# Second feed-forward block of a hybrid trunk by seven half-block products in four lots

**Profile.** The page is one execution under the profiler, slowest core; times in us unless marked ns, Lnnn a source line. Parts: engine busy times, 40 slices in busy tenths (PEclk is TensorE's granted clock), DMA queues, the critical chain, the costliest instruction groups (busy, mean ns, idle before and its releaser), DMA issues.

```text
span 2409.3 us, 43404 instructions
## 1 busy us (share of the span) xinstructions
PE 2353.9 (98%) x18393; PEld 2232.7 (93%) x18393; DVE 1571.2 (65%) x2156; ACT 914.9 (38%) x1297; POOL 454.9 (19%) x566
## 2 busy tenths in 40 slices
PE   8999999999999999999999999999999999999998
PEld 7999999999899999999999999989555599999998
DVE  7956955677655444458956957832788876666654
ACT  5533534443433222235533533234444433222222
POOL 0201200123001101001201230001212113444442
PEclk9999999999989999999999999999999999999999
DMA  4333334332115535333333352322544557889974
GB/s 132 106 102 88 101 97 136 87 83 80 51 53 152 159 103 153 103 104 99 98 112 88 112 99 75 88 79 59 158 157 158 169 157 226 295 294 300 299 236 169
DMA packets 445917, 326.20 MB, mean 135 GB/s; under 512 B 15993, under 2 KB 393125, under 8 KB 445581
## 3 DMA queue, kind: packets, MB, share of 16 engines
q1 hardware_dynamic: 425624, 273.33, 38.8%
q0 software_dynamic: 13232, 42.10, 4.9%
q10 hardware_dynamic: 6896, 8.44, 1.0%
HBM read 278.95 MB, written 44.99 MB: 134 GB/s over the span
## 4 chain that ended last, share of the span: by engine, by line
PE 85%; DVE 8%; DMA 3%; ACT 2%; issue 2%; SPq 0%; POOL 0%; DVEq 0%; ACTq 0%; POOLq 0%
PE ps L2606 56%; PE ps L2699 16%; PE ps L3237 3%; DMA m_c_ring<-in_state_mlstm_C 2%; PE ps L3029 2%; DVE m_qcs L2369 1%; PE ps L2842 1%; PE ps L3163 1%; PE ps L3209 1%; PE ps L2901 1%; DMA m_w_raw<-in_ffn_w_gate 1%; DVE m_rstd L1580 1%; DVE m_acc L2369 1%; PE ps L3150 0%; DVE m_w_lo L1565 0%
## 5 line engine op out<-in xcount | busy, mean ns | idle before, releaser
L2606 PE MATMUL ps<-m_n_hi,m_w_hi 128*128 128x260 f32 x2432 | 494.5, 285 | 6.0 <-DVE m_w_lo L1565 5.3
L2606 PE MATMUL ps<-m_n_hi,m_w_lo 128*128 128x260 f32 x2432 | 491.0, 284 | 0.0
L2606 PE MATMUL ps<-m_n_lo,m_w_hi 128*128 128x260 f32 x2432 | 490.3, 283 | 0.0
L1565 DVE TENSOR_TENSOR m_w_lo<-m_w_raw,m_w_hi 128x1024 fp32r<-128x1024 f32 (+1 forms) x226 | 305.6, 1352 | 255.6 <-ACT m_w_hi L837 159.7
L2606 PEld LDWEIGHTS ps<-m_n_hi,m_w_hi 128*128 128x128 f32 x2432 | 376.3, 189 | 9.3 <-issue 5.9
L2606 PEld LDWEIGHTS ps<-m_n_hi,m_w_lo 128*128 128x128 f32 x2432 | 376.0, 189 | 0.0
L2606 PEld LDWEIGHTS ps<-m_n_lo,m_w_hi 128*128 128x128 f32 x2432 | 375.3, 189 | 0.0
L837 ACT ACTIVATE m_w_hi<-m_w_raw 128x1024 fp32r<-128x1024 f32 (+1 forms) x194 | 213.9, 1103 | 189.5 <-PE ps L2606 183.4
L2606 PE MATMUL ps<-m_fh_hi,m_w_lo 128*128 128x260 f32 x1056 | 212.7, 283 | 0.0
L2606 PE MATMUL ps<-m_fh_hi,m_w_hi 128*128 128x260 f32 x1056 | 212.6, 283 | 0.1
L2606 PE MATMUL ps<-m_fh_lo,m_w_hi 128*128 128x260 f32 x1056 | 212.2, 282 | 0.0
(11 more groups left out here) (514 smaller groups left out, 4601.0 us busy)
## 6 DMA issues: line engine op xcount, KB each, us to landing
m_w_raw<-in_ffn_w_down SPq DMA_DIRECT2D x64, 704.0 KB, 4.6
m_c_ring<-in_state_mlstm_C SPq DMA_DIRECT2D x128, 256.0 KB, 3.8
m_u_ring<-in_state_mlstm_C SPq DMA_DIRECT2D x128, 256.0 KB, 6.0
out_C_s<-m_u_ring POOLq DMA_DIRECT2D x128, 256.0 KB, 5.6
m_w_raw<-in_ffn_w_gate SPq DMA_DIRECT2D x47, 512.0 KB, 5.0
m_w_raw<-in_ffn_w_up SPq DMA_DIRECT2D x47, 512.0 KB, 4.9
m_w_raw<-in_ev_w_in SPq DMA_DIRECT2D x32, 512.0 KB, 4.1
m_w_raw<-in_ml_w_in SPq DMA_DIRECT2D x32, 512.0 KB, 4.0
```

Of the source, the lines that this page charges most:

```text
L1565: v.tensor_tensor(w_lo[:, j % 2, 0:kt * P], w_raw[:, j % 2, 0:kt * P], w_hi[:, j % 2, 0:kt * P].bitcast(F32), ALU.subtract).then_inc(S("w_ ...
L2606: last = mm(out[:, t, :], w[:, j % 2, c], r[:, k0 + k, t * HT:(t + 1) * HT], start=start and k == 0 and n == 0, stop=stop and k == kt - 1 ...
```

**Starting point.**

| what | value |
|---|---|
| device time, median of 3 (lowest, highest) | 2403.82 us (2401.61, 2406.86) |
| the profiled execution: its own time, its span | 2411.09 us, 2409.3 us |
| mean granted TensorE clock | 0.993 |
| PE busy in the span | 2353.9 us (98%) |
| DVE busy in the span | 1571.2 us (65%) |
| chain that ended last: PE, DVE, DMA | 85%, 8%, 3% |
| stage 1, 723 to 1105 us: PE busy, DVE busy, ACT busy, POOL busy | 382.00, 185.80, 111.18, 39.65 us |
| stage 2, blocks of its first lot, 1131 to 1223 us: PE busy, DVE busy | 92.00, 81.17 us |
| stage 2, its first down units, 1223 to 1287 us: PE busy, DVE busy | 64.00, 26.97 us |
| one addition of a down result to x (DVE, 128x520) | 700 ns |
| one low part of a lot of weight quarters (DVE, 128x1536) | 1749 ns |

**Computes.**

```python
D_MODEL, D_FF, DEPTH = 1024, 2816, 2

def rmsnorm(x, g):
    xf = x.astype(jnp.float32)
    y = xf * lax.rsqrt(jnp.mean(xf * xf, axis=-1, keepdims=True) + EPS)
    return (y * g.astype(jnp.float32)).astype(x.dtype)
...
def swiglu(x, wg, wu, wd):
    return (jax.nn.silu(x @ wg) * (x @ wu)) @ wd
...
    for layer in range(DEPTH):
        ng = prm['norm_g'][layer]
        x = x + 0.5 * swiglu(rmsnorm(x, ng[0]), prm['ffn_w_gate'][layer, 0], prm['ffn_w_up'][layer, 0], prm['ffn_w_down'][layer, 0])
        hn = rmsnorm(x, ng[1])
        ...
        x = x + y
        x = x + 0.5 * swiglu(rmsnorm(x, ng[2]), prm['ffn_w_gate'][layer, 1], prm['ffn_w_up'][layer, 1], prm['ffn_w_down'][layer, 1])
    y = rmsnorm(x, prm['final_norm_g'])
```

**Patch.**

- Stage 1 is made like stage 2: one plain pair (counted in NPS), then 21 blocks by seven products, in four lots of 5, 5, 5 and 7 tiles (LOTS), each with its 8 down units behind it. Its operands, sums and hidden tiles get places of their own in SBUF.
- In stage 1 the DVE scales and adds a down result ahead of the low parts of the next down tile (`down_out` first where q == 1); the other stages keep the order.
- At both ends of stage 1 (the output projection of the mixer ahead of it, its last down units) the sums of squares for the norm and the sums of token halves, all but the last, go from DVE to POOL (`operand_sums`).
- The 16 state updates get a ring of three slots of their own and are spread over the first three down phases (units 0, 2, 4, 6) and over two blocks of each of the second and third lots.

```diff
--- before.py
+++ after.py
@@ -39,8 +39,8 @@
 EPS = 1e-6
 BIG = 1e30
 FB = KF // 2
-STG = (0, 2)
-NPS = (3, 1)
+NPS = (3, 1, 1)
+LOTS = ((0, 11, 22), (0, 5, 10, 15, 22), (0, 11, 22))
 LEVELS = [64, 32, 16, 8, 4, 2, 1]
 
 
...
@@ -364,20 +395,26 @@
 
 
 
+        NLOT = [len(x) - 1 for x in LOTS]
         first_unit, n_units = {}, 0
-        for name, n in (("up0", 2 * NPS[0]), ("dn0", 16), ("in_e", 32), ("out_e", 8), ("up1", 2 * KF + 16),
-                        ("up2", 2 * NPS[1]), ("dn2", 16), ("in_o", 32), ("out_o", 32), ("up3", 2 * KF), ("dn3", 16)):
+        for name, n in (("up0", 2 * NPS[0]), ("dn0", 16), ("in_e", 32), ("out_e", 8), ("up1", 2 * NPS[1]),
+                        ("dn1", 8 * NLOT[1]), ("up2", 2 * NPS[2]), ("dn2", 16), ("in_o", 32), ("out_o", 32), ("up3", 2 * KF), ("dn3", 16)):
             first_unit[name] = n_units
             n_units += n
 
-        BLOCKS = [(q, c, i, f) for q in range(2) for c in range(2) for i, f in enumerate(range(c * FB if c else NPS[q], (c + 1) * FB))]
-        FIRST = [[[w[0:2] for w in BLOCKS].index((q, c)) for c in range(2)] for q in range(2)]
-        LAST = [[FIRST[q][c] + FB - (0 if c else NPS[q]) - 1 for c in range(2)] for q in range(2)]
...
@@ -435,14 +472,20 @@
 
             return reach("c_qk", 3 * (n // 4) + n % 4) if n % 4 else reach("c_fa", n // 4 + 1)
 
-        def even_blocks(u):
-
-            c, i = divmod(u - first_unit["up1"], 2 * FB + KD)
-            i = i + 2 * FB * c
-            return (i // 2 - 1,) if i % 2 == 0 and 2 <= i < 2 + 4 * NS else ()
-
-        slot_base = lambda i: 128 if i < 4 else 64
-        kept_base = lambda i: 64 if i < 4 else 0
+        E_IN_DOWN, E_IN_UP = (0, 2, 4, 6), (1, 3)
+        E_DOWN = {(0, d): m for m, d in enumerate(E_IN_DOWN)}
+        E_UP = {}
+        for c in (1, 2):
+            for i in E_IN_UP:
+                E_UP[FIRST[1][c] + i] = len(E_DOWN) + len(E_UP)
+            for d in E_IN_DOWN:
+                E_DOWN[(c, d)] = len(E_DOWN) + len(E_UP)
+        ER = 3
+        assert sorted([*E_DOWN.values(), *E_UP.values()]) == list(range(2 * NS))
+        e_uses = [len(range(i, 2 * NS, ER)) for i in range(ER)]
+
+        slot_base = lambda i: (64 + 16 * e_uses[i] if i < ER else 64) if i < 4 else 16 * e_uses[i - 4] if i - 4 < ER else 0
+        kept_base = lambda i: 16 * e_uses[i] if i < ER else 0
 
         X_STAGE = {"dn0": 1, "out_e": 2, "dn1": 3, "dn2": 4, "out_o": 5, "dn3": 6}
...
+            def even_load(m):
+
...
+                    sp.wait_ge(S("e_sent"), 32)
+                if m >= ER:
+                    sp.wait_ge(S(f"u_kept{i}"), 16 * (m // ER))
+                sp.dma_start(e_upd[:, i, :].rearrange("p (h v) -> p h v", h=NH),
+                             a[("state_ret", "state_hgrn")[r]][b, 0].rearrange("h k v -> k h v")).then_inc(S(f"u_slot{i}"), 16)
+                sp.dma_start(e_upd[:, ER + i, :], e_scr[r, b:b + 1, :].to_broadcast([P, NH * P])).then_inc(S(f"u_slot{4 + i}"), 16)
...
@@ -579,15 +610,22 @@
                         if i >= 4:
                             sp.wait_ge(S("w_lo"), i - 3)
                         load(i, i % 2, src, KD, True)
-                for c in range(2):
-                    for b in range(FIRST[q][c] + c, LAST[q][c] + 1):
+                for c in range(NLOT[q]):
+                    for b in range(FIRST[q][c] + min(c, 1), LAST[q][c] + 1):
                         raw_load(b, wg, wu)
+                        if q == 1 and b == FIRST[1][0] + 1:
+                            for m in range(ER):
+                                even_load(m)
+                        if b in E_UP and E_UP[b] >= ER:
+                            even_load(E_UP[b])
                     sp.wait_ge(S("f_sum2"), LAST[q][c])
                     sp.wait_ge(S("f_lo"), lot(LAST[q][c] - 1, A_LOT))
                     for d in range(KD):
-                        load(DN[q] + KD * c + d, d % 2, wv[:, c * FB:(c + 1) * FB, d * P:(d + 1) * P], FB, d < 2)
-                        if c == 0 and d == 1:
-                            raw_load(FIRST[q][1], wg, wu)
+                        load(DN[q] + KD * c + d, d % 2, wv[:, LOTS[q][c]:LOTS[q][c + 1], d * P:(d + 1) * P], lot_tiles(q, c), d < 2)
+                        if c + 1 < NLOT[q] and d == 1:
+                            raw_load(FIRST[q][c + 1], wg, wu)
+                        if q == 1 and (c, d) in E_DOWN and E_DOWN[(c, d)] >= ER:
+                            even_load(E_DOWN[(c, d)])
             ffn_s(0)
             for u, (g, h) in enumerate(EV):
                 load(first_unit["in_e"] + u, u % 2, tile_cols(a["ev_w_in"][0], 4 * g + h), KD)
...
+            def acc_add(xs, d):
+
+                pool.wait_ge(S("x_sq"), KD * xs + d + 1)
+                pool.wait_ge(S("x_acc"), (KD + 1) * xs + d + 1)
+                nc.gpsimd.tensor_tensor(acc[:, :], acc[:, :], tmp[2 + d % 2][:, :], ALU.add).then_inc(S("x_acc"), 1)
+
+            def token_sums(q, j):
+
+                p = lambda i: bs[q][j % 2][:, i, :]
+                t1, t3, t2, t4 = (ts[q][j % 2][:, i, :] for i in range(4))
+                pool.wait_ge(S("f_st"), KD * q + 2 * j + 2)
+                if j >= 2:
+                    pool.wait_ge(S("f_tl"), NT * q + j - 1)
+                link(nc.gpsimd.tensor_tensor(t3, p(3), p(1), ALU.subtract))
+                nc.gpsimd.tensor_tensor(t1, p(1), p(0), ALU.subtract)
+                link(nc.gpsimd.tensor_tensor(t2, t3, p(0), ALU.add))
+                nc.gpsimd.tensor_tensor(t4, p(2), t2, ALU.subtract).then_inc(S("f_tt"), 1)
+
+            def operand_sums(q, xs):
+
+                for d in range(KD - 1):
+                    acc_add(xs, d)
+                    if d % 2:
+                        token_sums(q, d // 2)
             for b in range(FIRST[1][0]):
                 weight_sums(b)
 
...
+            def even_step(m):
+
                 new_value(m)
-                if m >= 2:
-                    keep_state(m - 2)
-            keep_state(2 * NS - 2)
-            keep_state(2 * NS - 1)
-            for i in range(4):
-                pool.wait_ge(S(f"u_kept{i}"), 64)
-            for b in range(FIRST[1][0], len(BLOCKS)):
+                if m:
+                    keep_state(m - 1)
+            operand_sums(1, X_STAGE["out_e"])
+            for c in range(NLOT[1]):
+                for b in range(FIRST[1][c] + min(c, 1), LAST[1][c] + 1):
+                    weight_sums(b)
+                    if b in E_UP:
+                        even_step(E_UP[b])
+                    if b == FIRST[1][-1] + 1:
+                        keep_state(2 * NS - 1)
+                for d in range(KD):
+                    if (c, d) in E_DOWN:
+                        even_step(E_DOWN[(c, d)])
+                if c + 1 < NLOT[1]:
+                    weight_sums(FIRST[1][c + 1])
+            operand_sums(2, X_STAGE["dn1"])
+            for i in range(ER):
+                pool.wait_ge(S(f"u_kept{i}"), kept_base(i))
+            for b in range(FIRST[2][0], len(BLOCKS)):
                 weight_sums(b)
-            pool.wait_ge(S("f_mm"), product(LAST[1][1], "P4"))
+            pool.wait_ge(S("f_mm"), product(LAST[2][1], "P4"))
             pool.dma_start(c_stage[:, :], a["state_mlstm_conv"].rearrange("b n j c -> (b n j) c")).then_inc(S("ld_conv"), 16)
             for i, name in enumerate(("ml_w_q", "ml_w_k", "ml_w_v")):
                 pool.dma_start(w4[:, i, :, :], a[name][0].rearrange("(k n) i o -> (n i) k o", n=32)).then_inc(S("ld_w4"), 16)
...
@@ -848,6 +924,8 @@
             def square(xs, d, dd):
                 act.wait_ge(S("x_add"), KD * xs + d + 1)
                 act.wait_ge(S("ones"), 1)
+                if xs in (X_STAGE["out_e"], X_STAGE["dn1"]) and d >= 2:
+                    act.wait_ge(S("x_acc"), (KD + 1) * xs + d)
                 nc.scalar.activation(tmp[2 + dd][:, :], x[:, d, :], ACT.Square)\
                     .then_inc(S("x_sq"), 1)
 
...
@@ -1013,45 +1092,28 @@
                     for d in range(KD):
                         if d + 2 < KD:
                             dn_high(q, c, d + 2)
-                        if c == 0:
+                        if c + 1 < NLOT[q]:
                             if d == 2:
-                                a_high(FIRST[q][1])
+                                a_high(FIRST[q][c + 1])
                             continue
                         if d + 1 == KD:
-                            hi(DN[q] + 2 * KD, 0, KD)
-                        xs = X_STAGE[f"dn{STG[q]}"]
-                        n_high(xs, d)
+                            hi(DN[q] + NLOT[q] * KD, 0, KD)
+                        xs = X_STAGE[f"dn{q}"]
+                        if q == 1:
+                            if d + 1 == KD:
+                                hi(first_unit["up2"] + 1, 1, KD)
+                            n_high_s(2, d)
+                        else:
+                            n_high(xs, d)
                         square(xs, d, d % 2)
-                        if q and d == 5:
```

(191 more changed lines are left out.)

253 lines of the change are left out of this document (77 added, 176 removed).

**After the run.** About level: a run takes 0.19% more time than it did.

| what | before | after |
|---|---|---|
| device time, median | 2405.86 us (17 runs) | 2410.05 us (17 runs) |
| ratio after to before, 95% interval | | 1.0019, 1.0011 to 1.0026 |
| span of the profiled execution | 2409.3 us | 2409.4 us |
| PE busy | 2353.9 us | 2330.1 us |
| DVE, ACT, POOL busy | 1571.2, 914.9, 454.9 us | 1697.5, 980.4, 587.6 us |

252 matmuls are gone and PE is busy 24 us less, and yet the kernel is some 4 us slower. The two profiled executions are equally long, because that of before was a slow one for its kernel (2411.09 us against the median of 2405.86 us), outside the part that the change touches too.

A forecast was written before the change was run, and what follows sets the result against it. PE was taken to bound stage 1. The copy of stage 2 gains 23 us, less 9 us for seams, catching up and updates: 14 us faster, 2390 us, range 2380 to 2400 us.

The forecast's parts named there:

- PE sets the end: Stage 1: PE hardly pauses there, its 3168 plain matmuls taking 381.4 us at 120 ns each, so PE bounds the time.
- 3168 matmuls become 2916: Stage 1: 252 matmuls go, 12 for each of 21 blocks, worth 30 us at the old pace.
- the blocks run at 122 ns: Stage 1's new blocks: 122 ns a matmul, as in stage 2, costing 3 us more.
- a copy of stage 2 is worth 23 us, start included: Stage 1: 30 us saved, less 3 us for slower blocks and about 3 us of PE idle at the start.
- at each seam PE stands about 1.5 us behind the scaling of the last result: Three seams in stage 1: DVE scales and adds (1.4 us), then makes the low part (1.57 us), against 1.45 us of product.
- seams, catching up and updates take back 9 us in all: Stage 1's short lots: about 1.5 us per seam, as much again for DVE catching up, updates inside four blocks; 9 us lost.
- DVE's own 346 ns: Short down units of stage 1: a state update in every second unit takes DVE four times 0.346 us.
- moving the sums for the norm and the token halves from DVE to POOL gives nothing: Stage 1's ends: POOL's sums relieve DVE where it wasn't late, so no gain was counted.
- The strongest way to a slower kernel: 24 short down units: DVE never catches up, PE waits 0.9 us more in each, 21 us; 2411 us; slower: 0.05.

**Why the prediction was wrong.**

The forecast was 14 us faster (2390 us); measured was 0.19% slower, 2410.05 against 2405.86 us. The direction was wrong; a slower kernel had been given a chance of 0.05. Two steps of the sum failed: nothing was set down for the two ends of stage 1, which lost 8.7 us, and the seams between lots and the state updates were put at 9 us, where they took about 17.

**The main cause.** Stage 1 does 252 matmuls less, 30 us at 120 ns each, but DVE, ACT and POOL have to feed it, and in short lots, at the seams (where one lot of tiles ends and the next begins) and at both ends they don't keep up. Of the 30 us stage 1 itself shows only 6.5 us (381.2 to 374.8 us in the profiles), and the two ends take more than that back: 4.4 us ahead of the stage (from a fixed point in the mixer's output projection to its first matmul, 51.7 to 56.1 us) and 4.3 us behind it (from its last matmul to the reciprocal of stage 2's norm, 8.8 to 13.1 us). The runs show what the loss is made of; their gains overlap and are not to be added:

- The 16 state updates inside the short lots. With them left out the kernel took 2399.91 us, and stage 1 was 7.8 us shorter. More than half of that comes from POOL's part: with three quarters of its multiplications left out alone, stage 1 was 4.2 us shorter (2403.44 us).
- The seams and the short down units. Without updates, three lots of 7, 7 and 8 tiles instead of four took 2393.40 us, 6.5 us less than four lots. Even so that is only some 12 us below the kernel before.
- The order at the seams. Scaling and adding the last down result before DVE makes the next lot's low part costs 4.1 us; with the two exchanged at the three seams alone the kernel took 2404.22 us.
- The first end. With each weight tile's parts made ahead of the operand work at both ends the kernel took 2403.05 us, and nearly the whole gain lies ahead of stage 1 (56.1 to 50.2 us, and 51.7 in the kernel before). By the trace of the kernel after, the 4.4 us there are a wait on a tile's low part longer by 0.8 us, the lower clock behind it (about 1.6 us), two pauses of 0.57 us between output units and 0.5 us of waiting at the stage's first matmul.

**Point by point.**

- That PE sets the end, that 3168 matmuls become 2916 and that the blocks run at 122 ns: right. PE busy fell from 2353.9 to 2330.1 us, and the long last lot ran 64.61 us for 528 matmuls (122 ns) without a hole.
- That a copy of stage 2 is worth 23 us, start included: here it failed first. I priced stage 1's two ends as those of the old kernel. But ahead of stage 1 the operands for half-block products are now prepared during output units of 48 matmuls, where plain operands were prepared before, and stage 2's during down units of 42 matmuls instead of 66. The ends lost 4.4 and 4.3 us, for which the sum had nothing. At the first the order in the queues is shown to be the cause; at the second it is open.
- That at each seam PE stands about 1.5 us behind the scaling of the last result: right in kind and size. With the order changed stage 1 was 4.1 us shorter for three seams, against 4.5.
- That seams, catching up and updates take back 9 us in all: about half of what it was. Stage 1 proper is 374.8 us, and stage 2, from which I copied, was put at about 358 us, so they took about 17 us. (2916 matmuls at 120.1 ns are 350.2 us and the slower pace in 1764 of them 3 us, so some 21 us were lost inside stage 1 in all, 0.9 us of it the four matmuls of the norm; the copy of stage 2 held nearly 5 of them.) I priced the updates by DVE's own 346 ns and gave POOL's share and what it does to DVE nothing.
- That moving the sums for the norm and the token halves from DVE to POOL gives nothing: right. With the sums back on DVE the kernel took 2410.25 us, the same.
- The strongest way to a slower kernel, DVE never catching up in short down units, was the right neighbourhood, but it named 21 us in one place; it was about 7 us more than forecast inside the stage and 9 us at its ends. That its 2411 us lies near the measured 2410.05 us is luck.

**What stays open.** The 4.3 us behind stage 1 came back neither with the sums on DVE (14.1 us there) nor with the weight tile first (12.5 us); with eight-tile down units and no updates 11.8 us were left, against 8.8 us before. In the kernel after, the trace shows there a wait of 3.9 us on a weight tile's low part and a lower clock behind it; with the tile first that wait is gone, but DVE scales the last down result 2.0 us after the last matmul, and the norm comes as late. The trace points to DVE's work in a down unit of 5.04 us: in the last three stretches of 5 us before stage 1 ends it is busy 4.85, 4.46 and 4.96 us, and with the sums back on DVE 4.97, 4.26 and 4.97 us, where in the kernel before, with its longer units, it was busy some 5.8 of 8 us. (The mean over all of these units, 34.7 of 44 us, hides it.) No run isolates this cause. How POOL's multiplications cost PE time, by lengthening DVE's instructions or by standing ahead of POOL's own weight sums, wasn't separated either: with three quarters of them left out, a DVE multiplication in the blocks fell from 741 to 589 ns in the mean, and ACT's idle time behind POOL's weight sums fell by 3.0 us as well. And the ledger of the touched stretches explains 2.3 us of the 4.2 us between the medians; the profiled executions differ by 2 to 3 us elsewhere too, so the rest isn't placed.

**What to carry to other kernels.**

When PE work is exchanged for work of the engines that feed it, price each stretch by the shortest unit in it: a unit of 30 matmuls at 120 ns gives DVE 3.6 us, whatever the average share says. Look at the ends of the stage as well, where the new form's operands are made during somebody else's units, and keep the tile that PE takes next ahead of that work in the in-order queues. Work on POOL beside a nearly full DVE was not free here, so take its price from a trace in which both are busy.

**What the runs showed of the hardware.**

- Some DVE instructions with both operands in SBUF were longer with POOL's update work beside them, those with one operand in PSUM weren't: the addition to x had a mean of 848 ns and a maximum of 1934 ns with the updates and 699 to 701 ns without them, the scaling from PSUM a mean of 696 ns with the updates and 699 ns without. The Trainium skill, page "SBUF — State Buffer", section "Who interferes with whom", says that a DVE instruction with two SBUF inputs contends with a GpSimd instruction that reads SBUF, and one with at most one SBUF input, outside the two-port modes, doesn't; the rows here agree. The sums at the end of stage 1 show it once more: the last two additions to x took 1.22 and 1.26 us with the sums on POOL, and 0.70 us each with the sums on DVE and POOL idle.
- POOL's instructions were longer as well. Its 128x128 multiplication took 363 ns in the median beside the plain stage and 610 ns (mean 874) beside the half-block products:

```profile
L709 POOL TENSOR_SCALAR m_u_ring<-m_u_ring,m_ks x64: 362/363/1727, 729.0 to 965.5; 128x128 f32<-128x128 f32 x64
```

```profile
L771 POOL TENSOR_SCALAR m_e_upd<-m_e_upd,m_ks x64: 362/610/2028, 765.2 to 977.0; 128x128 f32<-128x128 f32 x64
```

- A short wait can cost more than its length. With a 2.2 us wait of PE the granted clock was 0.73 over 4 us and 0.85 over the next 4, in which PE made 15 and 31 matmuls; with a 1.4 us wait at the same place in the kernel before it stayed at 1.00. Without the wait, with the weight tiles first, it stayed at 1.00 too. Behind the 3.9 us wait ahead of stage 2 the clock was 0.56 and 0.59 over two stretches of 2 us. With the weight tiles first it was 0.50 for 6 us behind a 2.9 us wait at stage 2's norm; at the same norm in the kernel before, behind 1.5 us, it was 1.00.
